# Post-mixer RMSNorm emitted per token tile inside the output projection, and one PSUM read for each Q/K block

**Profile.** How to read it: one execution, slowest core, us unless ns; L and a number is a source line. 1 busy time by engine, 2 the same in 40 slices (tenths; PEclk the granted TensorE clock), 3 DMA queues, 4 the chain that set the end, 5 groups by cost and what they waited for, 6 DMA issues and landing times.

```text
span 2438.2 us, 27190 instructions; the slowest of 8 cores (2426.8 to 2438.2 us)
## 1 busy us (share of the span) xinstructions
PE 1961.6 (80%) x9588; PEld 871.8 (36%) x9588; DVE 858.1 (35%) x1362; ACT 618.7 (25%) x963; POOL 153.5 (6%) x178
## 2 busy tenths in 40 slices
PE   2379999956657634278999996999996996999986
PEld 1224444412212211033444442444442442444433
DVE  1152222264234387753222235222126325222211
ACT  1041001034456556513100104110103304110111
POOL 0101111000000000000111110000100000000100
PEclk9999999979878776588999997999997998999999
DMA  4747775222010200243767871434332111444523
GB/s 98 134 59 103 108 109 64 34 36 50 33 61 31 50 1 0 35 53 52 97 98 108 113 103 19 53 44 61 44 44 43 70 18 19 51 52 52 68 56 76
DMA packets 207156, 146.14 MB, mean 60 GB/s; under 512 B 6172, under 2 KB 201136, under 8 KB 207024
## 3 DMA queue, kind: packets, MB, share of 16 engines
q0 software_dynamic: 186336, 116.93, 35.5%
q1 hardware_dynamic: 20688, 27.48, 3.5%
HBM read 252.91 MB, written 8.40 MB: 107 GB/s over the span
## 4 chain that ended last, share of the span: by engine, by line
PE 72%; DVE 10%; ACT 7%; issue 6%; DMA 5%; DVEq 0%; ACTq 0%; SPq 0%; POOL 0%; POOLq 0%
PE ps L158 71%; DVE SCR L172 6%; ACT SCR L169 3%; DVE SCR L181 2%; ACT WD L169 1%; PE ps L161 1%; DMA SCR<-w_ada 1%; ACT L169 1%; DMA WG<-btab 1%; DVE SCR L767 1%; DMA SCR<-xin 1%; DVE X L181 1%; DVE SCR L190 0%; ACT H L169 0%; DMA WG<-w_in 0%
## 5 line engine op out<-in xcount | busy, mean ns | idle before, releaser
L158 PE MATMUL ps<-H,WG 128*128 128x512 bf16 x4800 | 1067.6, 385 | 39.9 <-ACT SCR L169 31.4
L158 PEld LDWEIGHTS ps<-H,WG 128*128 128x128 bf16 x4800 | 473.1, 99 | 617.9 <-issue 74.3
L158 PE MATMUL ps<-SCR,WD 128*128 128x512 bf16 x2112 | 462.3, 379 | 0.0
L169 ACT ACTIVATE SCR<-ps 128x512 f32<-128x512 f32 (+1 forms) x336 | 197.7, 597 | 1033.9 <-PE ps L158 1033.8
L172 DVE TENSOR_TENSOR SCR<-SCR,ps 128x512 bf16<-128x512 f32 x264 | 181.3, 688 | 725.4 <-PE ps L158 710.5
L181 DVE SCALAR_TENSOR_TENSOR X<-ps,COEF,X 128x512 f32<-128x512 f32 x240 | 180.2, 751 | 403.5 <-PE ps L158 403.1
L158 PEld LDWEIGHTS ps<-SCR,WD 128*128 128x128 bf16 x2112 | 205.6, 98 | 241.3
L158 PE MATMUL ps<-SCR,ONESB 128*128 128x512 bf16 x272 | 133.9, 494 | 163.6 <-DVE SCR L172 115.7
L158 PE MATMUL ps<-SCR 128*128 128x512 bf16 (+1 forms) x576 | 150.8, 389 | 11.0 <-DVE SCR L172 9.0
L169 ACT ACT_TABLE_LOAD x35 | 44.9, 1283 | 354.5 <-PE ps L158 279.5
L158 PEld LDWEIGHTS ps<-SCR,ONESB 128*128 128x128 bf16 x272 | 28.2, 104 | 270.0 <-issue 266.2
(11 more groups left out here) (74 smaller groups left out, 764.9 us busy)
## 6 DMA issues: line engine op xcount, KB each, us to landing
SCR<-w_ada POOLq DMA_DIRECT2D x36, 1024.0 KB, 10.5
WG<-ffn_gate POOLq DMA_DIRECT2D x44, 512.0 KB, 7.6
WG<-ffn_up POOLq DMA_DIRECT2D x44, 512.0 KB, 5.8
WD<-ffn_down POOLq DMA_DIRECT2D x16, 768.0 KB, 9.3
WD<-ffn_down POOLq DMA_DIRECT2D x16, 640.0 KB, 8.3
WG<-btab SPq DMA_DIRECT2D x8, 896.0 KB
SCR<-xin SPq DMA_DIRECT2D x12, 512.0 KB
yout<-SCR SPq DMA_DIRECT2D x24, 256.0 KB
```

The lines of the kernel that those rows point to most:

```text
L158: self.P.op("pe", lambda e: e.matmul(out, lhsT, rhs, start=start, stop=stop), r, w, silent=(grp and not stop))
L169: self.P.op("act", lambda e: e.activation(out=out, in_=in_, func=func, **kw), r, w)
```

**Timings so far.**

| quantity | value |
|---|---|
| measured times, two runs | 2438.71 and 2488.09 us, median 2463.4 us |
| profiled execution, its own time | 2439.79 us |
| its span on the slowest core | 2438.2 us (cores: 2426.8 to 2438.2 us) |
| PE busy | 1961.6 us, 80% |
| DVE busy | 858.1 us, 35% |
| ACT busy | 618.7 us, 25% |
| chain that ended last | PE 72%, DVE 10%, ACT 7%, issue 6%, DMA 5% |
| first norm after a mixer, 1079 to 1122 us | 43.00 us: PE busy 21.96, DVE 30.33, ACT 24.92 |
| output projection before it, 1037 to 1079 us | 42.00 us: PE busy 41.12, DVE 18.00 |
| second norm after a mixer, 2015 to 2056 us | 41.00 us: PE busy 20.85, DVE 30.25, ACT 23.64 |
| Q/K projection, 573 to 620 us | 47.00 us: PE busy 32.61, DVE 20.25, ACT 25.81 |
| its rest, 620 to 668 us | 48.00 us: PE busy 30.49, DVE 9.58, ACT 22.49 |

**Reference program.**

```python
def trunk(x, cond, prm, past):                     # l = 0, 1
    ...
        hh = modulate(rms_norm(x, g[1]), mod[:, 3], mod[:, 4])
        if l % 2 == 0:
            y, new = mix_ab(hh, ...)               # attention | RG-LRU, then @ w_out
        else:
            y = fourier_mix(hh, prm['w_out_c'][l // 2])   # 2-D DFT, then @ w_out
        x = x + mod[:, 5][:, None, :] * y
        hh = modulate(rms_norm(x, g[2]), mod[:, 6], mod[:, 7])     # the post-mixer norm
        x = x + 0.5 * mod[:, 8][:, None, :] * swiglu(hh, ...)
...
def mix_ab(h, w_in, q_g, k_g, ...):
    proj = h @ w_in
    q, k, v, xb, gb = jnp.split(proj, ...)
    q = rms_norm(q.reshape(bsz, t, NA_HEADS, HEAD_DIM), q_g) * (HEAD_DIM ** -0.5)
    k = rms_norm(k.reshape(bsz, t, NA_HEADS, HEAD_DIM), k_g)
    ...
```

**Change tried.** The norm's body becomes a function for one tile, with its scratch at a chosen offset. The output projection loads both weight slabs first, has the token tile as its outer loop, uses two PSUM banks (4 and 5) instead of four, and calls the norm of a tile after the eighth output channel of that tile; the separate norm stage behind it goes. In the Q/K projection ScalarE copies the PSUM bank to SBUF as float32, VectorE squares the copy, and the later multiplications read the copy instead of PSUM.

```diff
-    SQ = scr(0, [8, 512], BF16)
-    RS = [scr(8 + 2 * i, [512], F32) for i in range(2)]
-    TMP = [scr(12 + 2 * i, [512], F32) for i in range(4)]
 
     def norm_mod(l, sub):
         for t in range(NT):
+            norm_tile(l, sub, t)
+
+    def norm_tile(l, sub, t, base=0):
+        SQ = scr(base, [8, 512], BF16)
+        RS = [scr(base + 8 + 2 * i, [512], F32) for i in range(2)]
+        TMP = [scr(base + 12 + 2 * i, [512], F32) for i in range(4)]
+        if True:
             n = 0 if t == 0 else 1
             tok = slice(t * 512, (t + 1) * 512)
             for c in range(8):
@@ -515,15 +519,16 @@
                 if bg is not None:
                     next(bg, None)
 
-    def out_proj(l, wdram, in_fn):
+    def out_proj(l, wdram, in_fn, after_tile=None):
         bank = [0]
-        for dg in range(2):
-            wv, wk = load_slab(wdram, dg * 512, 512)
-            for di in range(4):
-                d = dg * 4 + di
-                for t in range(NT):
-                    n = 0 if t == 0 else 1
-                    pb = 4 + bank[0] % 4
+        slabs = [load_slab(wdram, dg * 512, 512) for dg in range(2)]
+        for t in range(NT):
+            n = 0 if t == 0 else 1
+            for dg in range(2):
+                wv, wk = slabs[dg]
+                for di in range(4):
+                    d = dg * 4 + di
+                    pb = 4 + bank[0] % 2
                     bank[0] += 1
                     for k in range(8):
                         a, ks = in_fn(k, t)
@@ -531,6 +536,8 @@
                     xk = kk("X", [d], t * 512, t * 512 + 512)
                     g.stt(X[:, d, t * 512:(t + 1) * 512], PS[pb][:], cf(l, 1, 2, d, n), X[:, d, t * 512:(t + 1) * 512],
                           ALU.mult, ALU.add, psk(pb) + xk + [("COEF", l, 1)], xk)
+            if after_tile is not None:
...
         RSq = [scr(66 + 2 * i, [512], F32) for i in range(2)]
+        QRAW = [scr(70 + 2 * i, [512], F32) for i in range(2)]
...
                              [wk] + hk_all(t * 512, t * 512 + 512), psk(pb))
                     sq = SQq[t % 2]
-                    g.act(sq.v, PS[pb][:], AF.Square, psk(pb), sq.k())
+                    qr = QRAW[t % 2]
+                    g.cp(qr.v, PS[pb][:], psk(pb), qr.k(), eng="act")
+                    g.tt(sq.v, qr.v, qr.v, ALU.mult, qr.k(), sq.k())
                     p2 = 4 + (j * NT + t) % 2
                     g.mm(PS[p2][:], BLK[:], sq.v, True, True, ["BLK"] + sq.k(), psk(p2))
                     rs = RSq[t % 2]
                     g.act(rs.v, PS[p2][:], AF.Ln, psk(p2) + ["SM"], rs.k(), bias=SM[:, 40:41], scale=1.0 / 64)
                     g.act(rs.v, rs.v, AF.Exp, rs.k(), rs.k(), scale=-0.5)
-                    rd_ = psk(pb) + ["SM"] + rs.k()
...
+                    rd_ = qr.k() + ["SM"] + rs.k()
                     if which == 0:
                         for hh in range(2):
                             ps_ = slice(hh * 64, hh * 64 + 64)
-                            g.stt(Qz.v[ps_, j, 2 * t:2 * t + 2, hh, :], PS[pb][ps_, :].rearrange("p (b q) -> p b q", b=2), SM[ps_, 0:1],
+                            g.stt(Qz.v[ps_, j, 2 * t:2 * t + 2, hh, :], qr.v[ps_, :].rearrange("p (b q) -> p b q", b=2), SM[ps_, 0:1],
...
                                   rd_, Qz.k(j, 2 * t) + Qz.k(j, 2 * t + 1))
                     elif t == 0:
-                        g.stt(KFv, PS[pb][:], SM[:, 1:2], rs.v, ALU.mult, ALU.mult, rd_, KFk)
+                        g.stt(KFv, qr.v, SM[:, 1:2], rs.v, ALU.mult, ALU.mult, rd_, KFk)
...
                         g.cp(KOUT.v[:, :, j * 128:(j + 1) * 128], PS[p3][:].rearrange("p (a f) -> p a f", a=4), psk(p3), KOUT.k())
                     else:
-                        g.stt(Kb.v[:, j, tok], PS[pb][:], SM[:, 1:2], rs.v, ALU.mult, ALU.mult, rd_,
+                        g.stt(Kb.v[:, j, tok], qr.v, SM[:, 1:2], rs.v, ALU.mult, ALU.mult, rd_,
...
             return b.v[:, k % 4, t * 512:(t + 1) * 512], b.k(k % 4, e0=t * 512, e1=t * 512 + 512)
-        out_proj(l, w_out_ab[0], in_fn)
+        out_proj(l, w_out_ab[0], in_fn, after_tile=(lambda t: norm_tile(l, 2, t, base=20)) if stage >= 4 else None)
...
 
         def in_fn(k, t):
             return H[:, k, t * 512:(t + 1) * 512], kk("H", [k], t * 512, t * 512 + 512)
-        out_proj(l, w_out_c[0], in_fn)
...
@@ -861,7 +871,6 @@
         dbg_dump()
         if stage < 4:
             break
-        norm_mod(l, 2)
         bg = ada_gen(1) if l == 0 else iter(())
         ffn(l, 2, fw["ffn2_gate"], fw["ffn2_up"], fw["ffn2_down"], bg=bg, final=(l == 1))
```

More of the change, by code:

```diff
@@ L533, in out_proj @@
                           ALU.mult, ALU.add, psk(pb) + xk + [("COEF", l, 1)], xk)
+            if after_tile is not None:
+                after_tile(t)
     def mix_ab(l):
@@ L826, in in_fn @@
             return H[:, k, t * 512:(t + 1) * 512], kk("H", [k], t * 512, t * 512 + 512)
-        out_proj(l, w_out_c[0], in_fn)
+        out_proj(l, w_out_c[0], in_fn, after_tile=(lambda t: norm_tile(l, 2, t)) if stage >= 4 else None)
     def load_bd():
```

**Effect.** Slower: a run takes 1.6% more time than it did.

The changed kernel is slower: 2479.83 us median against 2438.98 us, a ratio of 1.0165 with a 95% interval of 1.0152 to 1.0178, or about 40 us. Of the two runs of before known when the prediction was made, the one of 2488.09 us was a disturbed run, in which the cores of one die run slower; the comparison here goes by undisturbed runs.

A forecast was written before the change was run, and what follows sets the result against it. The prediction took TensorE to bound the kernel, waiting in its own order for VectorE and ScalarE. Q/K +26, norms -7 and clock +3 gave +22 us on 2439: 2461 us, likely 2443 to 2482 us.

The forecast's parts named there:

- the Q/K part: Q/K projection: moving the square to VectorE lengthens the block period, Q 17 us and K 8 us, sum given as 26 us.
- The chain that was forecast: Q blocks: the square queues behind VectorE's two multiplications; 3.65 + 0.65 + 0.1 = 4.4 us per period, against 2.95 us.
- the Q term: Q part of the Q/K projection: 1.45 us more per block, for 12 blocks 17 us.
- 3 us for the clock: Interleaved norms: restarts at a lower clock may take half of the 7 us gain, entered as +3 us.
- The norm part: Norms inside the output projection: waits for squares and banks remain, so the gain is 3 to 4 us per norm, 7 in all.
- the restart: Interleaved norms: TensorE restarting at a lower clock after waits may take half of the 7 us gain.
- The rival named: Norms: 12 us saved per tile boundary, four boundaries, against 26 us; about 2417 us, not slower; no separate chance given.

**Why the prediction was wrong.**

**The main cause.** The changed kernel is 40 us slower because in the Q/K projection the square moved from ScalarE, which made it straight from PSUM, to VectorE, behind a copy. TensorE's next matmul needs that square, so the chain from one block to the next grew by one link and by a place in VectorE's queue. In a block without other delays the copy ended 2.79 us after the preceding BLK matmul (the one that sums a block's squares), just as the square did before (2.80 us); then 0.88 us passed until VectorE was done with the multiplications of the block before, and the square took 0.69 us: a period of 4.51 us instead of 2.95 us. The stretch of the 24 blocks went from 89.9 to 126.9 us on the slowest core. With only this part taken back the kernel took 2438.2 us (ratio to before 0.9994, interval 0.9984 to 1.0005). With the copy kept, but the square made by ScalarE from PSUM ahead of it, it took 2440.7 us. Reading PSUM twice was thus not a cost worth removing: VectorE's two multiplications of a block take 1.60 us from PSUM and from the copy alike. The added copy is no great cost either; the square behind it, in VectorE's queue, is. How that splits between the added link (0.69 us) and the queue (0.88 us) is read from the trace; no run separates the two.

**Direction of the Q/K part: right. Size: too small.** The prediction put 26 us on it, a period of 4.4 us in Q and 0.7 us more per block in K. Measured were 37 us: Q from 35.6 to 63.1 us, 27.5 us instead of 17; K 9.5 us instead of 8 (11.6 us on the median of the cores: 0.96 us more in a K period without other delays, where 0.7 had been forecast). The chain that was forecast is there, with a bare period of 4.5 to 4.6 us, which makes (4.55 - 2.95) x 12 = 19 us. The step that failed is the size of the Q term: it took this bare period for all twelve blocks, and only about three of the twelve ran at it. Two terms were left out:

- *The clock within the stage.* Before, the Q part ran at a granted clock of 1.00 and its eight-matmul groups took 1.89 us each. With longer idle times between them, about every other group took 3.1 to 3.6 us, near the lower of the two clock levels (1.2 GHz against 2.4 GHz), and the copy waited for it; the granted clock was 0.80. The prediction had 3 us for the clock, and had put it on the norms. With six added matmuls per block, in TensorE's idle time and of no use otherwise, the granted clock rose to 0.94 and the Q part fell from 63.1 to 59.3 us; on a core where every group ran at full speed (granted clock 1.00) it fell from 63.4 to 58.1 us, by 5 us. The Trainium skill, "TensorE: Matmul & The Clock Gate", Part 1, says that the throttled state is the default and that activity releases it; the trace agrees, in that more matmuls with the same chain gave faster ones.
- *The buffer.* The copy has two buffers, chosen by the tile number modulo two over three tiles, so at every change of channel group the copy waits for VectorE. Such a period is 5.37 us, 0.8 us longer, four times in Q: 3 us.

19 + 5 + 3 = 27 us, against 27.5 measured. The two terms are not independent, though: with a third buffer the waits went and the Q part fell by 2.5 us, but in the K part more groups ran at half speed (granted clock 0.73 instead of 0.87) and the kernel took 2479.5 us, no less. How the clock falls from one block to the next differs by run and core (in that run the stage took 129.2 us on five cores and 122.5 to 124.7 us on three), and what decides it there stays open.

**The norm part.** The prediction said that it would gain 3 to 4 us per layer, half of that lost to restarts at a lower clock, because TensorE takes its instructions in order: the sums of a tile stand ahead of the next tile's projection and wait 6.4 us for the squares, and with two PSUM banks the projection stops again two groups later. That mechanism was right: the waits measured 6.2 to 6.4 us, and 4.9 and 2.4 us (3.7 and 2.9 us in layer 1) until an X update freed a bank. Without the matmuls that run meanwhile, these waits cost 31.2 us in layer 0, where 32 us had been forecast, and 31.3 us in layer 1, against 35.2 and 33.7 us before: 6.4 us saved, where 7 had been forecast. The interleaved norm alone came to 0.9994 of the time before, 1.5 us less and not to be told from zero, where 4 us had been forecast. The term that was mis-sized is the restart: one group after such a stop took 3.6 us instead of 1.8 us, and the projection's matmuls, without the two groups behind each norm that the bank wait covers, took 38.5 and 38.3 us in the two layers for 20 groups, in place of 34.6 and 34.7 us at the pace of before (41.5 and 41.6 us for all 24). That is 7.5 us, where 3 had been put down. Not foreseen, too, was that the projection holds both weight buffers to its end, so that the FFN of layer 1 waited 3.0 us for its weights; its wait of 2.2 us for the last tile's norm fell away in return.

What the bank stops cost, with their restarts, was then shown: with six banks in place of two, and the Q/K part taken back, the kernel took 2420.9 us, a ratio of 0.9925 (0.9897 to 0.9954), 17 us less than with two. The Trainium skill, "Perfetto Trace Analysis", section "Matmuls" under "Optimizing Tensor Performance", advises rotating independent matmul groups through different PSUM banks so that their evacuation overlaps the next group; this measurement agrees with it and puts 17 us on it here.

**The sum.** Forecast +26 - 7 + 3 = +22 us, measured +40 us. Of the 18 to 19 us missing, 10.5 us are in Q, 1.5 us in K and 2.5 us in the norm. The remaining 4 us are not traced to a cause: the slowest core of the changed kernel reaches the first BLK matmul 2.3 us later already, and loses another 2 us behind the projection of layer 1. The rival named, norms that overlap far better than the order allows and outweigh the Q/K part, did not come about.

**What to carry to other kernels.**

When one engine runs in order and waits once per block for a value made elsewhere, count the links of that one chain, and ask behind what each link queues on its engine; a value that the next matmul needs goes first, on the engine whose queue is free at that moment, and a copy that only frees a buffer goes behind it. The busy share doesn't tell which engine that is: in the Q part before, ScalarE was busy for 22.5 of 35 us and VectorE for 16.5 us, and the square was still better off on ScalarE. A wait that grows between matmuls has a second price, because the matmuls behind it may run at half speed, and the granted clock of that part before the change (1.00 in Q) doesn't show it. When stages are interleaved, count the PSUM banks that must cover the other engine's busy time: two groups of 1.75 us don't cover 8 us, six do.

**What was not expected of the hardware.**

Removing a wait gave nothing back, because on most cores the clock took it: with a third buffer the groups of the slowest core's Q part alternated almost strictly between 1.89 and 3.3 to 3.5 us, and the granted clock of the K part was 0.73 instead of 0.87. Added matmuls whose result nobody reads made the Q part 3.8 us shorter, with the granted clock at 0.94 instead of 0.80.
